# One stage for projection, decays and state space mixer on one core

## The diff under test

`project`, `decays` and `ssd` become one stage, `project_and_scan`. The channels are cut in 53 tiles of 128 instead of 27 blocks of 256, in an order of their own (`W_TILES`), and the weights come from an array that the host lays out in units of 256 KB (4 k-tiles of 128 x 128; five load buffers, four of `whi` and `wlo`). The first two tiles go unit by unit together, so that both use u as it is built; x is loaded again for that, in eight buffers. The mixer's instructions stand between weight units: a table says after which unit each engine takes up each piece. x, B, C and the small columns no longer pass through DRAM; q, k, v, half of z and `arow` still do. The mixer works on one group of eight heads at a time; M is the sum of both directions before the product with x; `E` has two buffers instead of four. All loads and stores are issued by SP. Loops are written out.

```diff
-            project(nc, dr, cols, x_sb, rs)
...
-            decays(nc, dr, tq, ident)
-            ssd(nc, dr, cols, tq, ident)
+            project_and_scan(nc, dr, cols, rs, tq, ident)
...
+W_TILES = [("s", 0), ("B", 0), ("C", 0)] + [("x", n) for n in range(4)] + [("k", n) for n in range(8)] + [("B", 1), ("C", 1)] \
+    + [("z", n) for n in range(4)] + [("x", n) for n in range(4, 8)] + [("v", n) for n in range(8)] + [("q", n) for n in range(2)] \
+    + [("z", n) for n in range(4, 8)] + [("q", n) for n in range(2, 8)] + [("z", n) for n in range(8, 16)]
...
+    UK, DEEP, SLOTS, XR, OB = W_UK, 5, 4, 8, 3
+    PAIR = 2
+    seq = [(t, h) for h in range(W_U) for t in range(PAIR)] + [(t, h) for t in range(PAIR, len(W_TILES)) for h in range(W_U)]
+    last = [seq.index((t, W_U - 1)) for t in range(len(W_TILES))]
...
+    evac_at = {last[t] + 4: t for t in range(len(W_TILES))}
+    taps_at = {last[t] + 5: t for t in convs}
+    silu_at = {last[t] + 6: t for t in convs}
+    store_at = {last[t] + 12: t for t in obs if stored_out(t)}
+    SCAN0, HEAD0 = [33, 105], [56, 128]
...
+                turn_at.setdefault(last[t] + 3 + part, []).append((kinds, W_TILES[t][1], part))
...
+    step_at = {SCAN0[g] + 2 * (2 * t + d): (g, t, d) for g, t, d in steps}
+    head_at = {HEAD0[g] + 2 * n: g * HG + n for g in range(SSD_G) for n in range(HG)}
...
+            def _(sp):
+                def load_decay(n):
...
+                    if n >= 2:
+                        sp.wait_ge(m_ready, n - 1)
...
+                        sp.dma_start(E[:, n % 2, d, :, :].rearrange("p c q -> p (c q)"),
+                                     dr.arow[n + d * SSD_H, 0:LAT].partition_broadcast(P)).then_inc(e_loaded[n % 2], 16)
...
+                for i in range(NU + TAIL):
+                    if i < NU:
+                        if i >= DEEP:
+                            sp.wait_ge(lo_ready, i - DEEP + 1)
+                        sp.dma_start(stage[:, i % DEEP, :, :].rearrange("p k n -> p (k n)"), dr.in_units[seq[i][0], seq[i][1]])\
+                            .then_inc(w_loaded[i % DEEP], 16)
+                    if i in (1, 3):
+                        for k in range(2 * i - 2, 2 * i + 2):
+                            load_x(k)
+                    if i == 4:
+                        sp.dma_start(neg[:], dr.consts[:, C_NEG:C_NEG + 2 * P].rearrange("p (d q) -> p d q", d=2)).then_inc(c_loaded, 16)
...
+                    if i - 3 in head_at:
+                        load_decay(head_at[i - 3])
...
+            def _(pe):
+                def start_unit(i):
+                    t, hu = seq[i]
+                    if hu == 0 and t >= 2:
+                        if is_conv(t - 2):
+                            pe.wait_ge(taps_done, conv_no[t - 2] + 1)
+                        else:
+                            pe.wait_ge(evacuated, t - 1)
+                    pe.wait_ge(lo_ready, i + 1)
...
+                    if i == 13:
+                        pe.wait_ge(dec_d, 3)
...
+                def between(i):
+                    decay(i)
+                    if i in step_at:
+                        step(step_at[i])
+                    if i - 2 in head_at:
+                        diag(head_at[i - 2])
+                    for e in turn_at.get(i, ()):
+                        turn(e)
...
+                pe.wait_ge(c_loaded, 48)
...
+                for i in range(PAIR * W_U, NU):
+                    start_unit(i)
+                    for k in range(UK):
+                        mm = products(i, k)
+                    mm.then_inc(unit_done, 1)
+                    between(i)
...
+            def _(act):
+                def split(i):
+                    act.wait_ge(w_loaded[i % DEEP], 16 * (i // DEEP + 1))
+                    if i >= SLOTS:
+                        act.wait_ge(unit_done, i - SLOTS + 1)
+                    act.activation(whi[:, i % SLOTS, :, :], stage[:, i % DEEP, :, :], ACT.Copy).then_inc(hi_ready, 1)
...
+                for i in range(PAIR * W_U, NU + TAIL):
+                    if i < NU:
+                        split(i)
+                    if i in evac_at:
+                        evacuate(evac_at[i])
+                    if i in silu_at:
+                        t = silu_at[i]
+                        act.wait_ge(taps_done, conv_no[t] + 1)
+                        act.activation(target(t), target(t), ACT.Silu).then_inc(silu_done, 1)
+                    decay(i)
+                    if i - 1 in head_at:
+                        exponential(head_at[i - 1])
...
+                def weights(n):
+                    dve.wait_ge(e_ready, n + 1)
+                    for d in range(2):
+                        for c in range(LCH):
+                            dve.scalar_tensor_tensor(out=E[:, n % 2, d, c, :], in0=E[:, n % 2, d, c, :],
+                                                     scalar=tq[:, Q_DT, c, n + d * SSD_H:n + d * SSD_H + 1], in1=cb[:, c, :], op0=ALU.mult, op1=ALU.mult)
+                    dve.drain()
+                    if n >= 2:
+                        dve.wait_ge(diag_done, n - 1)
+                    dve.tensor_tensor(M[:, n % 2], E[:, n % 2, 0], E[:, n % 2, 1], ALU.add).then_inc(m_ready, 1)
...
+                for i in range(PAIR * W_U, NU + TAIL):
+                    if i < NU:
+                        split(i)
+                    if i - 4 in step_at:
+                        step(step_at[i - 4])
+                    if i in taps_at:
+                        taps(taps_at[i])
+                    if i - 3 in head_at:
+                        weights(head_at[i - 3])
+                    for e in turn_at.get(i - 4, ()):
+                        take(e)
+                    decay(i)
...
+                    if i - 6 in head_at:
+                        add_head(head_at[i - 6])
```

More of the change, by code:

```diff
@@ L985, in _ @@
+                for s in range(OB):
+                    sp.wait_ge(stored[s], 16 * stores_upto([t for t in obs if ob_no[t] % OB == s][-1]))
+                sp.wait_ge(y_stored, 128)
             @block.gpsimd
@@ L1011, in _ @@
[L1011 to L1022 removed]
+                pool.wait_ge(dec_done, 1)
@@ new lines, in products @@
+                def products(i, k):
+                    t, hu = seq[i]
+                    kt = hu * UK + k
+                    if t < PAIR:
+                        pe.wait_ge(u_left, kt + 1)
+                    for n, (w, ut) in enumerate(((whi, u_hi), (whi, u_lo), (wlo, u_hi))):
+                        at = dict(start=(kt == n == 0), stop=(kt == KT - 1 and n == 2))
+                        mm = pe.matmul(lat[t % 2][:], w[:, i % SLOTS, k, :], ut[:, kt, 0:LAT], **at)
+                        if width(t) > LAT:
+                            mm = pe.matmul(ctx[t % 2][:, 0:CTX], w[:, i % SLOTS, k, :], ut[:, kt, LAT:TOK], **at)
+                    return mm
@@ L1070, in _ @@
[L1070 to L1079 removed]
+                    if s in off_no:
+                        pe.wait_ge(h_ready, st_no[g, t - 1, d] + 1)
+                        pe.wait_ge(tmp_ready, off_no[s])
+                        pe.matmul(s2[:], bcT[:, 1, c * P:(c + 1) * P], h[:, d, :], start=True, stop=True).then_inc(off_done, 1)
@@ new lines, in exponential @@
+                def exponential(n):
+                    act.wait_ge(e_masked, n + 1)
+                    for d in range(2):
+                        for c in range(LCH):
+                            op = act.activation(E[:, n % 2, d, c, :], E[:, n % 2, d, c, :], ACT.Exp,
+                                                bias=tq[:, Q_NA, c, n + d * SSD_H:n + d * SSD_H + 1])
+                    op.then_inc(e_ready, 1)
+                act.wait_ge(sc_ready, 1)
+                for q in range(W_U):
+                    for n in range(PAIR):
+                        split(PAIR * q + n)
+                    for k in range(4 * q, 4 * q + 4):
+                        round_u(k)
@@ new lines, in _ @@
+                for n in range(2):
+                    dve.scalar_tensor_tensor(out=sc[:, n, :], in0=cols[:, m0 + 3 * KT * n:m0 + 3 * KT * n + KT], scalar=1.0, in1=cols[:, w0:w0 + KT],
+                                             op0=ALU.add, op1=ALU.mult)
+                dve.drain().then_inc(sc_ready, 1)
+                for q in range(W_U):
+                    for n in range(PAIR):
+                        split(PAIR * q + n)
+                    for k in range(4 * q, 4 * q + 4):
+                        make_u(k)
```

1066 lines of the change are left out of this document (471 added, 595 removed).

## The program it belongs to

```python
u_l = rms_norm(h_lat, pre_w) * (1 + scale_l) + shift_l      # u_c from the context likewise
z, xbc, dt, qkv, b, a = _split_proj(u @ w_in)                # 2048, 1536, 32, 3072, 16, 16 columns
xbc = silu(conv5(xbc, conv_ssd_w) + conv_ssd_b);  qkv = silu(conv5(qkv, conv_gdn_w))
ssd = ssd_mixer(xbc, dt, ...)          # 16 heads of 64, 2 groups, state 128, chunks of 128, both directions
gdn = gdn_mixer(qkv, b, a, ...)        # 8 heads of 128
y = [ssd_out_norm(ssd, z[:1024]), gdn_out_norm(gdn, z[1024:])]
```

## Where the time went without the edit

| | us |
|---|---|
| median of three runs (lowest, highest) | 4025.9 (4019.9, 4026.09) |
| profiled execution | 4024.04 |
| its span, first to last instruction | 4022.4 |
| PE busy in the span | 3641.2 (91%) |
| DVE, ACT, POOL busy | 1835.3, 1430.2, 400.0 |

### Its profile

The page is one execution under the profiler, slowest core; times in us unless marked ns, Lnnn a source line. Parts: engine busy times, 40 slices in busy tenths (PEclk is TensorE's granted clock), DMA queues, the critical chain, the costliest instruction groups (busy, mean ns, idle before and its releaser), DMA issues. The chain is left out here.

```text
span 4022.4 us, 48447 instructions
## 1 busy us (share of the span) xinstructions
PE 3641.2 (91%) x18596; PEld 3000.6 (75%) x18596; DVE 1835.3 (46%) x2750; ACT 1430.2 (36%) x1995; POOL 400.0 (10%) x366
## 2 busy tenths in 40 slices
PE   7969999999656599699796999999999999999998
PEld 5858878888526489589674777778877777778887
DVE  7673443442356567667416444443323434443332
ACT  6662222222113311411223655542222555542221
POOL 1420000000053121121001000000000000000000
PEclk8989999999885799799898999999999999999999
DMA  9842233234222300200333222223343222223332
GB/s 364 283 136 78 84 107 92 81 98 120 62 93 63 117 1 1 95 1 1 137 125 113 78 84 78 88 94 96 103 136 105 83 73 84 84 78 110 95 131 89
DMA packets 174700, 396.58 MB, mean 99 GB/s; under 512 B 17072, under 2 KB 90032, under 8 KB 174000
## 3 DMA queue, kind: packets, MB, share of 16 engines
q1 hardware_dynamic: 162816, 349.64, 27.0%
q0 software_dynamic: 11696, 44.38, 3.2%
HBM read 357.39 MB, written 36.57 MB: 98 GB/s over the span
## 5 line engine op out<-in xcount | busy, mean ns | idle before, releaser
L2061 PE MATMUL lay_acc<-lay_u_hi,lay_whi 128*128 128x512 f32 x2240 | 898.3, 401 | 0.0
L2061 PE MATMUL lay_acc<-lay_u_hi,lay_wlo 128*128 128x512 f32 x2240 | 874.6, 390 | 0.0
L2061 PE MATMUL lay_acc<-lay_u_lo,lay_whi 128*128 128x512 f32 x2240 | 873.4, 390 | 0.0
L2357 DVE TENSOR_TENSOR lay_wlo<-lay_stage,lay_whi 128x1024 fp32r<-128x1024 f32 x288 | 360.8, 1254 | 525.7 <-ACT lay_whi L2198 525.3
L2061 PEld LDWEIGHTS lay_acc<-lay_u_hi,lay_whi 128*128 128x128 f32 x2240 | 421.6, 188 | 107.0 <-issue 21.9
L2061 PEld LDWEIGHTS lay_acc<-lay_u_lo,lay_whi 128*128 128x128 f32 x2240 | 421.7, 188 | 91.2 <-issue 6.7
L2061 PEld LDWEIGHTS lay_acc<-lay_u_hi,lay_wlo 128*128 128x128 f32 x2240 | 421.2, 188 | 89.8
L2198 ACT ACTIVATE lay_whi<-lay_stage 128x1024 fp32r<-128x1024 f32 x288 | 302.9, 1054 | 473.4 <-PE lay_acc L2061 417.1
L499 PE MATMUL proj_lat<-proj_u_hi,proj_whi 128*128 128x512 f32 x848 | 339.3, 400 | 43.7 <-DVE proj_wlo L480 23.6
L499 PE MATMUL proj_lat<-proj_u_hi,proj_wlo 128*128 128x512 f32 x848 | 337.1, 398 | 0.0
L480 DVE TENSOR_TENSOR proj_wlo<-proj_stage,proj_whi 128x1024 fp32r<-128x1024 f32 (+1 forms) x108 | 129.9, 1205 | 452.2 <-ACT proj_whi L474 448.5
(11 more groups left out here) (404 smaller groups left out, 5820.7 us busy)
## 6 DMA issues: line engine op xcount, KB each, us to landing
lay_stage<-units_dram SPq DMA_DIRECT2D x288, 512.0 KB, 3.5
proj_stage<-in_w_in_dram SPq DMA_DIRECT2D x104, 512.0 KB, 3.7
front_stage<-in_w_ada_dram SPq DMA_DIRECT2D x96, 512.0 KB, 5.0
front_stage<-in_w_kv_dram SPq DMA_DIRECT2D x32, 512.0 KB, 4.9
out_stage<-in_w_out_dram SPq DMA_DIRECT2D x16, 1024.0 KB, 5.1
ssd_E<-scr_arow SPq DMA_DIRECT2D x32, 256.0 KB, 4.4
tokens_x_sb<-in_xT_dram SPq DMA_DIRECT2D x4, 1536.0 KB, 9.8
scr_kvT<-proj_obuf POOLq DMA_DIRECT2D x16, 384.0 KB, 4.9
```

The costliest lines, as they stand in the source:

```text
L2061: mm = pe.matmul(bank_of(t)[:], w[:, i % SLOTS, k, :], u[:, kt, :], start=(kt == n == 0), stop=(kt == KT - 1 and n == 2))
L2357: dve.tensor_tensor(wlo[:, i % SLOTS, :, :], stage[:, i % DEEP, :, :], whi[:, i % SLOTS, :, :].bitcast(F32), ALU.subtract)\
```

## Expected

Projection was taken as PE-bound, decays and mixer as chains between engines. Start 16, products 753, lower clock 2, mixer 70, stalls 28, end 6: 875 us in place of 1067, so 3832 us, range 3800 to 3890.

## Measured

The kernel now needs 3.9% less time.

The changed kernel takes 3866.3 us (median of three runs, 3862.3 to 3866.6) against 4025.9: 0.9605 of the time before, 95% interval 0.9583 to 0.9627, 159.6 us less. The forecast was 3832, in a range of 3800 to 3890; its own narrower range, 3810 to 3860, was passed by 6 us. The span of the profiled execution is 3864.8 us. Its new stage runs from the first load at 263.62 to the next stage's first load at 1170.32: 906.7 us, where the three stages before took 1067.1 and the forecast said 875.

What follows compares the result with a forecast made beforehand.

Steps and rivals of the forecast that it cites:

- start: New stage's first load to PE's first product: 16 us, bounds 10 and 22, for x and constants to land.
- Products: Projection matmuls on PE: number and shapes unchanged, 1.06 us per wide and 0.68 per narrow k-tile, 753 us in all.
- Decays: Units 11 to 21: reciprocals on DVE between splits were to stall PE 5 us, bounds 0 and 15.
- the mixer's work on PE: Mixer matmuls and transposes put between weight units: 70 us on PE, bounds 60 and 105.
- The end: Last product to the next stage: 6 us with stores from SP, where 10 us passed before.
- the building of u: First two tiles: u built at 2.07 us per k-tile, 33 us, hidden under products; 2 us added for lower clock.
- The heads' step: Units 56 to 72 and 128 to 144: 18 us per two heads; PE stalls 2 us, then 14 us.
- rival (a): The heads' loop, not PE, becomes the bound: 10 us a head, 34 us of stall, 3860 us; chance 0.18.
- The rule on table loads: ACT's silu/exponential switches in the second group: by the skill's drain, 11 us more, 3843 us; not in the forecast.
- (c): Unrolled list slows instruction feed at every unit: at 1.2 us a unit 254 us lost, 4086 us; chance 0.03.
- (d): Mixer work drops PE's clock to the lower level around it: 135 us more, 3967 us; chance 0.03.
- Stores on SP and smaller weight units: Stores moved to SP's queue behind weight loads, and 256 KB units instead of 512: each to cost nothing.

Runs made afterwards that it cites:

- e10_three: The changed kernel with a third buffer for E, in the space of the weighed x, all orders unchanged: 3839.4 us, 0.9543 of the kernel before.
- e1_round: The changed kernel with ACT scaling and rounding the same k-tile of u in one go: 3849.2 us, 0.9566 of the kernel before.
- e12_two: The changed kernel with only the edits of e1_round and e10_three, every other order kept: 3817.1 us, 0.9493 of the kernel before.

## Review

### Why the prediction was right, and where it was not

By its own sum: start 16, measured 279.51 - 263.62 = 15.9, though made up otherwise: the constant that ended the wait was issued 8.3 us in, not 5, and landed 7.5 us later, not 12.7. Products 753: as said, from the same k-tiles. The first eight units were to cost their products and 2 us, 36; they cost 59.6. That term was 23.6 short. Heads were to stall PE for 16 us. Their waits are 24.3; behind the four longest of them PE ran at 1.2 GHz, which cost 8 in the next units and 4 in the heads' own products: 36. (e10_three and the changed kernel differ by 31.5 in the two stretches; e10_three keeps 4.7 of waits.) Decays 5, measured 5 (waits of 1.3 and 2.4 after units 11 and 13, and 1.6 in the slow unit behind). The rest, the mixer's work on PE with evacuation, turns and changes of kind, was to be 77 and is what remains of 906.7: 67. The end 6, measured 3.9. Together 23.6 + 20 - 10 - 2 = 32 us more than 875. With some 3 us by which the rest of the execution runs longer, that is the distance from 3832 to 3866.

*The step that failed is "So the building of u, formerly half idle time on PE, now hides under products: 16 x 2.07 = 33 us".* The pace 2.07 came from the earlier trace rows, where ACT scales and rounds one k-tile in turn. The new `round_u` was in the diff, with its `k - 1`; I carried the old loop's pace over without following the new order through both engines; the new pace is 3.93 us a k-tile. e1_round shows that this order alone is the 22 us. No rival held it either.

*The heads' step was mis-sized, and rival (a) was the better account of it.* I added the stations of a head to 18 us for two and put the taps beside them; in the list they stand between exponential and weights, so the round of two is 21.7. Rival (a) set 10 us a head and 34 us of stall, measured 10.3 and 36. For the first group alone I had 2 us; it lost about 11.

*How far it was luck.* The time lies in the range of 3800 to 3890, but that range reached so far up for rival (a), whose sum holds nothing for u's ring. That (a)'s 3860 is nearer than 3832 is in part chance: its stall of heads is right, but its 15 for the decays (measured 5) and its 77 for the rest (67) stand where the 23.6 us of u should.

*The rule on table loads.* 21 of the stage's 26 loads belong to heads and silus; the group on ACT above shows one at 928.95, 0.02 us after silu ended, and the exponential 0.01 us after its end. The exponentials take 2.45 us with a load ahead of them (930.24) and without one (918.75). The 11 us more by the Trainium skill, "ScalarE: Activation LUTs", "What ACT_TABLE_LOAD costs", are not in this trace: the load costs its 1.28 us.

*What held.* (c), the unrolled feed: units without mixer work take 4.24 and 2.72 us to the end of the stage. (d): the clock is 0.99 or more wherever PE isn't made to wait. Stores on SP and smaller weight units cost nothing that shows; no run takes them apart. That all this fits beside the products, the core of the forecast, is shown by e12_two, whose stage is 852 us, 23 less than the forecast.

### What to carry over

When a loop over two engines is rewritten, write down for each engine which index it handles when, and go round the ring once; a pace read from the old loop is no price for the new one. When work is laid between units, the question for each ring is how long one buffer is away, with everything that stands in the lists between its steps, against the work of the engine to be fed; one more buffer did here alone what no single change of order did, and what took three of them and another order of tiles together. A wait that the trace names need not be the one to cut: the sum of a head was named for all 24 us, and moving it gave 7.

### What the hardware showed that I had not expected

Some of the short waits cost PE more than their length. After the 7.4 us at 921 the granted clock was 0.50 from 928.5 to 931 (0.50 is the lower level, 1.2 GHz), the head's products took 1.94 us where others take 1.00, and the unit that followed took 4.4 us in place of 2.8; after the 4.9 us at 963.5 it was again 0.50 (windows of the changed kernel, columns as above):

```profile
290.00:300.00 10.00, 5.50 (x29) 4.08 (x27) 4.44 (x5) 6.21 (x11) 0.00 (x0) 1.00 0.42 137
306.00:309.00 3.00, 3.00 (x11) 2.47 (x10) 0.90 (x2) 2.04 (x3) 0.00 (x0) 0.50 0.85 281
598.00:640.00 42.00, 37.47 (x215) 31.86 (x213) 31.99 (x69) 24.48 (x52) 11.30 (x8) 1.00 0.31 103
921.00:928.50 7.50, 0.13 (x1) 0.00 (x1) 6.52 (x11) 2.94 (x5) 2.94 (x2) 0.66 0.32 102
928.50:931.00 2.50, 2.47 (x10) 2.40 (x11) 2.50 (x9) 2.47 (x5) 0.00 (x0) 0.50 0.00 0
970.00:973.00 3.00, 3.00 (x9) 2.42 (x9) 2.63 (x7) 0.00 (x0) 0.00 (x0) 0.50 0.28 81
```

Over the two groups this made 12 us beside 24 of waiting. Not every wait did it. Where PE had only waits of 1.5 to 1.7 us for u, from 290 to 300, the clock stayed at 1.00; after one of 2.8 us for u, at 305.4, it was 0.50 from 306 to 309; and around the first group's waits of 2.2 and 2.0 us at heads, from 598 to 640, it stayed at 1.00. What decides between these no run here tests. With the third buffer (e12_two, above) the stretch of the second group runs at 1.00, so the same edit took away most of the waits and all of their echo.
